# A new order of the engines' queues in six places of a two-block transformer kernel

## The diff under test

The same operations are issued, in another order, in six places. Head: GpSimd rounds the first unit before the second root. Recurrent mixer: casts, gates, exponentials, GELUs and products are reordered on ScalarE and VectorE. Second block's keys and values: the last slab of keys and values and the first compressor unit stand ahead of the rounding of the value sums. Differential end: VectorE reads the last gate products between the variance and the root. Mixed product: `accumulate_last` takes each of its two units, and waits for its left side, when it first needs it, and ScalarE casts one unit earlier. Layer norms: the low half of the first tile's turned input stands ahead of the second tile's last statistics, and the second tile is turned in the middle of a gate tile.

```diff
@@ -551,5 +551,7 @@
             root(0)
-            root(1)
+            pool.wait_ge(sig["zn_dve"], 1)
             pool.wait_ge(raw_landed[0], raw_at[0])
             pool.tensor_copy(whi[0][:, :], raw[0][:, :]).then_inc(sig["rounded_first"], 1)
+            root(1)
             pool.memset(xb[:, :, 0:CONV - 1], 0.0).then_inc(sig["zero_pad"], 1)
@@ -661,5 +663,10 @@
 
+                units_ = []
                 for t in range(NT):
                     for n in range(2):
-                        for x_, (hi, lo, lh, ll, c0) in enumerate(halves):
+                        for x_, (key, lh, ll, c0, there) in enumerate(halves):
+                            if len(units_) == x_:
+                                units_.append(take(key))
+                                pe.wait_ge(*there)
+                            hi, lo = units_[x_]
                             wh, wl = (x[:, :].rearrange("p (k n) -> p k n", n=D) for x in (hi, lo))
@@ -783,3 +790,3 @@
 
-                def gate_tile(b, t):
+                def gate_tile(b, t, aside=None):
 
@@ -788,2 +795,4 @@
                     for k in range(KD):
+                        if k == 4 and aside is not None:
+                            aside()
                         if k % 4 == 0:
@@ -806,4 +815,3 @@
                 gate_tile(0, 0)
-                gate_tile(1, 0)
-                turn_tile(1)
+                gate_tile(1, 0, lambda: turn_tile(1))
                 for b in range(2):
@@ -820,5 +828,4 @@
                     accumulate(5, hi, lo, mh, ml, 2 * ((b - 2) % 4), b == 2, False)
-                last = [(*take(("down", 2, b)), mh, ml, 2 * (b % 4)) for b in (nb - 2, nb - 1)]
-                pe.wait_ge(sig["h_split"], g0 + nb)
-                accumulate_last(last)
+                accumulate_last([(("down", 2, b), mh, ml, 2 * (b % 4), (sig["h_split"], g0 + b + 1))
+                                 for b in (nb - 2, nb - 1)])
 
@@ -1338,5 +1345,3 @@
                 accumulate(4, hi, lo, mh, ml, 2 * u4, u4 == 0, False)
-            last = [(*take(("mix", u4)), mh, ml, 2 * u4) for u4 in (2, 3)]
-            pe.wait_ge(sig["mg_ready"], 8)
-            accumulate_last(last)
+            accumulate_last([(("mix", u4), mh, ml, 2 * u4, (sig["mg_ready"], 2 * u4 + 2)) for u4 in (2, 3)])
             turn_tile(0)
@@ -1571,22 +1576,23 @@
             split_ahead(("y", 3))
-            recurrence_exp(2)
-            product(0)
-            gelu(3)
             gate_group(3)
-            product(1)
+            product(0)
             split_ahead(("y", 4))
+            recurrence_exp(2)
+            product(1)
+            split_ahead(("y", 5))
             recurrence_exp(3)
             product(2)
-            split_ahead(("y", 5))
             recurrence_scan(2)
+            split_ahead(("rnn_out", 0))
             recurrence_scan(3)
+            gelu(3)
             gelu(4)
             gelu(5)
-            for u6 in range(6):
+            split_ahead(("rnn_out", 1))
+            product(3)
+            split_ahead(("rnn_out", 2))
+            product(4)
+            product(5)
+            for u6 in range(3, 6):
                 split_ahead(("rnn_out", u6))
-                if u6 == 0:
-                    product(3)
-                elif u6 == 1:
-                    product(4)
-                    product(5)
 
@@ -1632,2 +1638,3 @@
             keys_T(1, vcmpT[:, 0:2, :], P, 0)
+            kv_slab(3)
             act.wait_ge(sig["sum_v"], 1)
@@ -1636,3 +1643,2 @@
                          work_f[:, half_v * i:half_v * (i + 1)]).then_inc(sig["bv_round"], 1)
-            kv_slab(3)
 
@@ -1855,2 +1861,4 @@
                     split_ahead(("branch", c0, x_))
+                if c0:
+                    split_ahead(("mix", 0))
                 for j in range(4):
@@ -2135,27 +2143,26 @@
             split_ahead(("y", 3))
-            recurrence_exp(2)
+            gate_group(3)
             recurrence_scan(1)
-            take_and_finish(("g", 3))
             product_low(0)
             product(1)
-            gate_group(3)
             split_ahead(("y", 4))
-            product_low(1)
+            recurrence_exp(2)
             product(2)
-            recurrence_exp(3)
+            product_low(1)
             split_ahead(("y", 5))
-            product_low(2)
+            recurrence_exp(3)
             recurrence_scan(2)
-            for u6 in range(6):
+            product_low(2)
+            split_ahead(("rnn_out", 0))
+            product(3)
+            recurrence_scan(3)
+            split_ahead(("rnn_out", 1))
+            product_low(3)
+            product(4)
+            product(5)
+            split_ahead(("rnn_out", 2))
+            product_low(4)
+            product_low(5)
+            for u6 in range(3, 6):
                 split_ahead(("rnn_out", u6), 1 if u6 == 5 else 2)
-                if u6 == 0:
-                    recurrence_scan(3)
-                    product(3)
-                elif u6 == 1:
-                    product_low(3)
-                    product(4)
-                    product(5)
-                elif u6 == 2:
-                    product_low(4)
-                    product_low(5)
 
@@ -2233,2 +2240,3 @@
             keys_T(1, vcmpT[:, 2:4, :], P, 1)
+            split_ahead(("kv", 3, 0))
             sum_v = work_f[:, 0:n_v].rearrange("p (k g c) -> p g c k", g=G1, c=NC)
@@ -2250,2 +2259,3 @@
                    flat(hth[i][:, :, :])[:, 0:half_v].bitcast(F32), ALU.subtract).then_inc(sig["bv_split"], 1)
+            split_ahead(("hid", 0))
             dve.wait_ge(sig["slab_act"], 2)
@@ -2630,2 +2639,4 @@
                        ALU.add).then_inc(sig["ob_var"], 1)
+                    gates_b((gate2_at[n2 + 1], gate2_end[0])[t])
                     dve.wait_ge(sig["ob_rstd"], t + 1)
@@ -2640,3 +2651,3 @@
                     softmax2(i)
-                if i - 1 in gate2_at:
+                if i - 1 in gate2_at and i < n2 + 2:
                     gates_b(gate2_at[i - 1])
@@ -2655,5 +2666,4 @@
                        ALU.subtract).then_inc(sig["a_split"], 1)
-            for c in gate2_end:
-                split_ahead(("gates2", c // 2))
-                gates_b(c)
+            gates_b(gate2_end[1])
+            split_ahead(("gates2", gate2_end[1] // 2))
 
@@ -2697,2 +2707,4 @@
                     add_half(acc, t, n, ALPHA).then_inc(sig["added"], 1)
+                    if n and between is not None:
+                        between()
                     dve.wait_ge(sig["added"], 4 * acc + 2 * t + n + 1)
@@ -2703,4 +2715,2 @@
                 ts(stat[:, 4 + t:5 + t], mv[:, t, 1:2], EPS2, None, ALU.add).then_inc(sig["stat_done"], 1)
-                if between is not None:
-                    between()
                 if t == 0:
```

More of the change, by code:

```diff
@@ L1571, in scalar_program @@
             split_ahead(("y", 3))
+            gate_group(3)
+            product(0)
+            split_ahead(("y", 4))
             recurrence_exp(2)
-            product(0)
-            gelu(3)
-            gate_group(3)
             product(1)
-            split_ahead(("y", 4))
+            split_ahead(("y", 5))
             recurrence_exp(3)
             product(2)
-            split_ahead(("y", 5))
             recurrence_scan(2)
+            split_ahead(("rnn_out", 0))
             recurrence_scan(3)
+            gelu(3)
             gelu(4)
             gelu(5)
-            for u6 in range(6):
-                split_ahead(("rnn_out", u6))
-                if u6 == 0:
-                    product(3)
-                elif u6 == 1:
-                    product(4)
-                    product(5)
+            split_ahead(("rnn_out", 1))
[4 more added lines that the diff above has]
+            for u6 in range(3, 6):
+                split_ahead(("rnn_out", u6))
             transition(0, 0, "g01")
@@ L2135, in vector_program @@
             split_ahead(("y", 3))
-            recurrence_exp(2)
+            gate_group(3)
             recurrence_scan(1)
-            take_and_finish(("g", 3))
             product_low(0)
             product(1)
-            gate_group(3)
             split_ahead(("y", 4))
+            recurrence_exp(2)
+            product(2)
             product_low(1)
-            product(2)
+            split_ahead(("y", 5))
             recurrence_exp(3)
-            split_ahead(("y", 5))
+            recurrence_scan(2)
             product_low(2)
-            recurrence_scan(2)
-            for u6 in range(6):
-                split_ahead(("rnn_out", u6), 1 if u6 == 5 else 2)
-                if u6 == 0:
-                    recurrence_scan(3)
-                    product(3)
-                elif u6 == 1:
-                    product_low(3)
-                    product(4)
-                    product(5)
-                elif u6 == 2:
-                    product_low(4)
-                    product_low(5)
+            split_ahead(("rnn_out", 0))
[9 more added lines that the diff above has]
+            for u6 in range(3, 6):
```

(1 more changed line is left out.)

## The program it belongs to

```python
def rglru_mixer(h, w_in, conv_w, conv_b, w_ra, b_ra, w_ix, b_ix, lam, w_out):   # recurrent mixer
    u = h @ w_in
    xb, yb = u[..., :D_RNN], u[..., D_RNN:]
    y = jax.nn.gelu(yb)
    xc = lax.conv_general_dilated(
...
    r = jax.nn.sigmoid(jnp.einsum('bsni,nij->bsnj', xg, w_ra) + b_ra).reshape(B, S, D_RNN)
    i = jax.nn.sigmoid(jnp.einsum('bsni,nij->bsnj', xg, w_ix) + b_ix).reshape(B, S, D_RNN)
    log_a = -RGLRU_C * r.astype(jnp.float32) * jax.nn.softplus(-lam.astype(jnp.float32))
    a = jnp.exp(log_a)
    mult = jnp.sqrt(-jnp.expm1(2.0 * log_a))
    bx = mult * (i * xc).astype(jnp.float32)
...
    return (rec * y) @ w_out            # rec: h_t = a_t h_(t-1) + bx_t

def shared_kv(h, kv_norm_g, kv_w, cmp_pos_k, cmp_w1_k, cmp_w2_k, cmp_pos_v, cmp_w1_v, cmp_w2_v):
    hn = rmsnorm(h, kv_norm_g)
    kv = hn @ kv_w
...
    kc = compress_blocks(k_cmp, cmp_pos_k, cmp_w1_k, cmp_w2_k)   # gelu((blocks + pos) @ w1) @ w2
    vc = compress_blocks(v_cmp, cmp_pos_v, cmp_w1_v, cmp_w2_v)

def second_block(x, ...):
        proj = jnp.einsum("bsd,dn->bsn", u, w_in[l])
        q_a, k_a, v_a, q_b, k_b, v_b, g = jnp.split(proj, splits, axis=-1)
...                                     # o_a: attention with a bias; o_b: differential attention, rms_norm
        gates = jax.nn.sigmoid(g + b_gate[l])
        g_a, g_b = jnp.split(gates, 2, axis=-1)
        merged = (g_a * jnp.einsum("bsk,kd->bsd", o_a, w_branch_a[l])
                  + g_b * jnp.einsum("bsk,kd->bsd", o_b, w_branch_b[l]))
        mix = jnp.einsum("bsd,de->bse", merged, w_out[l])
        x = layer_norm(DEEPNORM_ALPHA * x + mix, ln1_g[l], ln1_b[l])
        h = jnp.square(jax.nn.relu(jnp.einsum("bsd,df->bsf", x, w_ff1[l])))
        ff = jnp.einsum("bsf,fd->bsd", h, w_ff2[l])
        x = layer_norm(DEEPNORM_ALPHA * x + ff, ln2_g[l], ln2_b[l])
```

## The kernel as it stood

| what | value |
|---|---|
| time, median of 3 runs | 1124.83 us (1122.72 to 1128.36) |
| the profiled execution's own time | 1124.38 us |
| its span in the profile | 1122.6 us |
| TensorE (PE) busy | 1075.5 us, 96% of the span |
| weight loads of TensorE (PEld) busy | 977.0 us, 87% |
| VectorE (DVE) busy | 716.4 us, 64% |
| ScalarE (ACT) busy | 566.8 us, 50% |
| mean granted clock of TensorE | 0.994 |
| read from HBM | 181.45 MB, 163 GB/s over the span |

### Profiler output for the unedited kernel

How to read it: one execution, slowest core, us unless ns; L and a number is a source line. 1 busy time by engine, 2 the same in 40 slices (tenths; PEclk the granted TensorE clock), 3 DMA queues, 4 the chain that set the end, 5 groups by cost and what they waited for, 6 DMA issues and landing times.

```text
span 1122.6 us, 17256 instructions
## 1 busy us (share of the span) xinstructions
PE 1075.5 (96%) x7210; PEld 977.0 (87%) x7210; DVE 716.4 (64%) x937; ACT 566.8 (50%) x801; POOL 32.2 (3%) x46
## 2 busy tenths in 40 slices
PE   6998899999999999998999999999999998999997
PEld 5997689999988899776899999998789878899996
DVE  6888756545558766775565555585657686655556
ACT  6899464433446454654543453454456343444441
POOL 1100010000000000000100000000000100000000
PEclk9999999999999899999999999999999999999999
DMA  6654556555545665001476556545343464655541
GB/s 209 205 168 150 170 175 226 183 192 187 187 151 151 172 218 198 1 1 38 135 267 206 194 174 207 188 161 184 113 141 123 155 200 136 223 192 186 195 141 37
DMA packets 127868, 183.61 MB, mean 164 GB/s; under 512 B 7040, under 2 KB 103488, under 8 KB 127664
## 3 DMA queue, kind: packets, MB, share of 16 engines
q1 hardware_dynamic: 126272, 178.08, 48.3%
q0 software_dynamic: 1232, 4.08, 1.3%
q10 hardware_dynamic: 288, 0.36, 0.1%
HBM read 181.45 MB, written 1.05 MB: 163 GB/s over the span
## 4 chain that ended last, share of the span: by engine, by line
PE 58%; DVE 6%; ACT 1%; issue 1%; POOL 0%; DVEq 0%; ACTq 0%
PE bank L608 55%; PE bank L611 3%; DVE wlo L1895 2%; DVE xres L1901 1%; ACT whi L1364 1%; DVE work L1895 1%; DVE work L1901 0%; DVE bn L2699 0%; DVE xtl L1895 0%; DVE ob L1895 0%; DVE o L1895 0%; DVE bank L1895 0%; POOL sub_stat L595 0%; DVE pT L2419 0%; DVE ml L1901 0%
## 5 line engine op out<-in xcount | busy, mean ns | idle before, releaser
L1895 DVE TENSOR_TENSOR wlo<-raw,whi 128x2048 fp32r<-128x2048 f32 (+2 forms) x173 | 389.3, 2256 | 226.5 <-ACT whi L1364 226.1
L1364 ACT CAST whi<-raw 128x2048 fp32r<-128x2048 f32 (+4 forms) x172 | 322.0, 1879 | 169.1 <-PE bank L608 169.1
L608 PE MATMUL bank<-xth,whi 128*128 128x256 f32 x1280 | 360.1, 282 | 5.3 <-DVE wlo L1895 2.9
L608 PE MATMUL bank<-xtl,whi 128*128 128x256 f32 x1280 | 357.3, 280 | 0.0
L608 PE MATMUL bank<-xth,wlo 128*128 128x256 f32 x1280 | 355.5, 280 | 0.0
L608 PEld LDWEIGHTS bank<-xth,whi 128*128 128x128 f32 x1280 | 240.6, 189 | 9.1 <-issue 3.6
L608 PEld LDWEIGHTS bank<-xth,wlo 128*128 128x128 f32 x1280 | 242.8, 191 | 0.0
L608 PEld LDWEIGHTS bank<-xtl,whi 128*128 128x128 f32 x1280 | 240.7, 189 | 1.3
L608 PE MATMUL bank<-whi,xth 128*128 128x512 f32 (+2 forms) x208 | 80.1, 395 | 5.7 <-DVE xtl L1895 5.7
L608 PE MATMUL bank<-wlo,xth 128*128 128x512 f32 (+2 forms) x208 | 77.4, 382 | 0.0
L1351 ACT ACTIVATE pb<-bank,nm 128x128 f32<-128x128 f32 (+1 forms) x96 | 39.7, 418 | 70.4 <-DVE nm L2591 31.6
(11 more groups left out here) (277 smaller groups left out, 1456.5 us busy)
## 6 DMA issues: line engine op xcount, KB each, us to landing
raw<-in_ffn_w_gu SPq DMA_DIRECT2D x40, 1024.0 KB, 5.1
raw<-in_w_ff SPq DMA_DIRECT2D x32, 1024.0 KB, 5.2
raw<-in_ffn_w_down SPq DMA_DIRECT2D x22, 1024.0 KB, 5.1
raw<-in_w_in SPq DMA_DIRECT2D x20, 1024.0 KB, 5.1
raw<-in_a_w_in SPq DMA_DIRECT2D x12, 1024.0 KB, 6.3
raw<-in_b_w_q SPq DMA_DIRECT2D x8, 792.0 KB, 5.7
raw<-in_a_w_out SPq DMA_DIRECT2D x6, 1024.0 KB, 4.9
raw<-in_kv_w SPq DMA_DIRECT2D x6, 1024.0 KB, 5.3
```

Source lines behind the costliest of these rows:

```text
L608: return pe.matmul(out_, lhs, rhs, start=start, stop=stop, skip_group_check=True)
L1364: act.copy(hi_of(u)[0:np_, 0:n], raw[u % N_RAW][0:np_, 0:n]).then_inc(sig["rounded"], 1)
L1895: return dve.tensor_tensor(out_, x, y, op)
```

## Timing with the edit

Faster: a run takes 1.5% less time than it did.

| | before | after |
|---|---|---|
| median | 1124.83 us | 1108.24 us (1106.17 to 1109.04) |
| the profiled execution's own time | 1124.38 us | 1109.04 us |
| its span | 1122.6 us | 1107.2 us |
| TensorE busy | 1075.5 us | 1073.6 us |
| ScalarE busy, instructions | 566.8 us, 801 | 563.6 us, 798 |

The ratio of the times is 0.9852, with an interval of 0.9833 to 0.987: the changed kernel is 14.6 to 18.8 us faster. TensorE does the same work, and its idle time fell from 47.1 to 33.6 us: what went is mostly its waiting.

What follows compares the result with a forecast made beforehand. TensorE, busy 96% of the span, sets the end, so only its waiting or slow time can be won. Terms -7 - 2.6 - 1.7 - 1.9 - 2 + 0.5 = -14.7 gave about 1110.5 us; predicted 1111 us, range 1104 to 1119.

Steps and rivals of the forecast that it cites:

- The mixer: Recurrent mixer, 84 to 150 us: reordering leaves about 1 to 2 us of TensorE's waits; counted -7 us.
- The keys and values: First compressor unit: the 2.61 us wait goes, -2.6 us; half of the 3.4 us low-clock loss behind it, -1.7 us.
- The differential end: Differential end: the wait for gT goes with the earlier gate reads; counted -1.9 us.
- the mixed product: Mixed product: gains nothing worth counting.
- the layer norm: Layer norm: the turn inside gate_tile and earlier x3_low hide about 2 of 3.8 us of waits for xtl.
- The head: Kernel's head: GpSimd's copy ahead of root(1) makes the second root wait 1.9 us for its data; counted +0.5 us.

## Review

### Why the forecast of the sum held, and which of its steps missed

The change made the kernel 16.6 us faster at the median, 1124.83 to 1108.24 us, a ratio of 0.9852 (0.9833 to 0.987). Forecast were 1111 us, with 1104 to 1119 us as the range. The main cause is the recurrent mixer's new order: alone in the kernel before it took 1113.49 us, a ratio of 0.9907 (0.9877 to 0.9937), and the first instruction of TensorE behind the mixer came 8.9 us earlier.

1. The mixer, forecast at -7 us: the mechanism held, the term was too small. In the trace the new order gave 8.5 us between 84 and 143 us. TensorE waited there 8.8 us for low halves of weights and for the products' low halves, and 1.7 us after it. The estimate had left 1 to 2 us of waits, which was right, but had priced each removed wait at its recorded length: 7.1 us of them went, and the other 1.4 us stand in no recorded wait. That excess is general in these traces: where a wait of 0.85, 1.00, 2.53 or 2.61 us went elsewhere, TensorE came 1.1, 1.3, 2.8 and 2.8 us earlier. The busy time of the two stretches, from the kernel before and then from the changed one (PE is the first number behind the length, ACT the fourth), shows where:

```profile
84.00:112.00 28.00, 24.37 (x179) 22.20 (x178) 22.50 (x29) 27.82 (x35) 0.00 (x0) 1.00 0.42 150
112.00:140.00 28.00, 22.79 (x96) 17.86 (x97) 20.88 (x20) 13.85 (x12) 0.00 (x0) 1.00 0.52 166
```

```profile
84.00:112.00 28.00, 26.57 (x196) 24.81 (x196) 24.73 (x33) 26.86 (x33) 0.00 (x0) 1.00 0.58 203
112.00:140.00 28.00, 27.65 (x126) 22.47 (x125) 21.97 (x25) 16.35 (x21) 0.00 (x0) 1.00 0.59 189
```

   Up to 112 us ScalarE was the limit: it was busy for 27.82 of 28 us while TensorE waited 3.6 us for low halves of weights, 2.12 us of it at once. The new order not only brings each cast forward, it also groups the functions. The sigmoids of the third and fourth gate groups stand together, as do the two exponentials and the three late GELUs, so that between 84 and 114 us ScalarE loads 4 tables instead of 7. These lines of the kernel before are three of the seven, each at a change of function, and with the change there are 798 instructions on ScalarE in place of 801:

```profile
89.79 1.28 ACT L1351 ACT_TABLE_LOAD   x1
...
93.93 1.28 ACT L1351 ACT_TABLE_LOAD   x1
...
97.64 1.28 ACT L1351 ACT_TABLE_LOAD   x1
```

   Three loads of 1.28 us are 3.8 us of the engine that is the limit there; no run had the grouping without the earlier casts, so their shares aren't known. The Trainium skill, on its page "ScalarE: Activation LUTs" (What ACT_TABLE_LOAD costs), puts a load at about 1283 ns plus a drain; the trace agrees on the load, and a drain of its own isn't seen in it: the load at 89.79 us starts within 0.02 us of the end of the cast ahead of it, and the exponential follows at 91.08 us.

   Behind 112 us ScalarE was busy for only 13.85 of 28 us, and 5.2 of the 8.8 us of waits stand here: 1.31, 3.04 and 0.85 us. The longest comes from a chain of handovers. A product on VectorE (xb) stood late in its queue, behind a split and a scan; ScalarE sat idle for it, then cast it and the next unit; VectorE then sat idle for that cast before it could make the low halves, and TensorE waited for the last of them. These lines are the kernel before, then the changed one, where the product stands ahead of the scan:

```profile
122.40 0.62 ACT L1545 CAST ch<-xb 128x512 fp32r<-128x512 f32 x1 [5.70 <-DVE xb L1895]
...
124.86 2.29 DVE L1895 TENSOR_TENSOR wlo<-raw,whi 128x2048 fp32r<-128x2048 f32 x1 [2.49 <-ACT whi L1364]
127.07 0.69 DVE L1895 TENSOR_TENSOR cl<-xb,ch 128x512 fp32r<-128x512 f32 x1
...
127.90 0.71 PE L608 MATMUL bank<-whi,ch 128*128 128x512 f32 x2 [3.04 <-DVE cl L1895]
```

```profile
114.98 0.69 DVE L1903 TENSOR_TENSOR xb<-xb,rr 128x512 f32<-128x512 f32 x1
...
116.56 1.86 DVE L2101 TENSOR_TENSOR_SCAN rr<-xc,ii 128x256 f32<-128x256 f32 x3
...
121.35 0.70 PE L610 MATMUL bank<-whi,ch 128*128 128x512 f32 x2 [0.35 <-DVE cl L1903]
```

2. The keys and values, forecast at -2.6 us for the wait and -1.7 us for half of the low clock behind it: right in size, for a reason only half right. The wait of 2.61 us went and the clock there rose from 0.58 to 1.00, 5.8 us together at that place. But 1.4 us were lost again behind the next small wait, 0.87 us for qT near 431 us, where the clock was 0.79 over 8 us; the kernel before had that wait at full clock. Net that is -4.4 us, and the new order of the keys and values alone gave 3.9 us at the median (ratio 0.9964, 0.9949 to 0.998). So part of the low clock moved on, though not always: behind the wait for qT it stood in four of the five traced kernels with this order, and not in the fifth (the changed kernel with the mixed product's part undone), whose clock was 1.00 there; in the three with the old order it stood in none.

3. The differential end, forecast at -1.9 us: 2.7 us in the trace. Reading the gate products while the root is awaited removed both waits of TensorE (0.85 and 1.00 us), and the matmuls behind them start 1.1 and 1.3 us earlier. The remaining 0.3 us lie ahead of the two waits and their cause is open; no run had this part by itself.

4. The mixed product, forecast at nothing, and the layer norm, forecast at -2 us: the step that failed is the first. The waits of this stretch were read from their sums. So a wait of 2.53 us for the last unit of the mixed product was overlooked, and 0.70 us of the 3.8 us for turned inputs (xtl), which stand ahead of the mixed product and stayed, were put down to the norm. Taking each unit when it is first needed does remove the 2.53 us, and TensorE comes to the norm 1.9 us earlier than it would have. It gains next to nothing by that. VectorE, busy in the changed kernel for 9.79 of the 10 us from 910 to 920 us, sets when the norm's output is ready, so the wait moves there, and a low clock came behind it: 0.66 over 10 us in the changed kernel, 3.4 us lost, at a place that ran at 1.00 before (0.83 and 1.7 us lost in two other traces with the same mixed product).

   That part alone left the time where it was (ratio 1.0008, 0.9986 to 1.003), and undone in the changed kernel it left the clock at 1.00 there and the time the same (1107.73 against 1108.24 us; its trace lost 2.2 us more to a longer low clock near 510 us, far from the edit). In that trace the stretch from 905 to 960 us was 2.1 us shorter than in the kernel before, which is the forecast of -2 us for the norm; with both parts, in the changed kernel, it was 0.3 us shorter. So the mixed product's part, forecast at nothing, cost 1.8 us there (0.6 to 0.7 us in two other comparisons of traces, whose low clock was shorter), though it gave 0.35 us at the last product of the kernel. The norm's own part earned its term: without it 4.2 us of waits for the turned input stand in place of 1.95 us, and the median was 1111.31 us. Up to the last matmul both parts together gave 0.7 us (-1.9 + 1.2).

5. The head, forecast at +0.5 us: at the second tile it costs 0.7 us in the change's own trace and in the two others with the new head, beyond what later inputs cost, and 0.9 us with them against the changed kernel with the head's old order. By 84 us the changed kernel is 0.9 us behind the kernel before, but kernels that share its old head differ by more than that at this place (from 0.3 us ahead to 2.0 us behind), so that what it costs the whole kernel isn't shown. VectorE's scaling does drop from 2.16 to 0.49 us, but the root ahead of it comes 2.3 us later (12.08 against 9.78 us), since GpSimd waits first for data that land at 10.2 us and then copies for 1.89 us. On the scaling beside the copy, the Trainium skill, page "SBUF — State Buffer" (Who interferes with whom), says that VectorE, in its modes that use both ports, and GpSimd share a port pair which the one that issues first holds for a whole instruction; the trace agrees, the scaling that was issued behind the copy took 2.16 us and ended 0.35 us behind the copy's end.

In the trace the terms were -8.5, -4.4, -2.7 and -0.7 us and +0.9 us up to 84 us, -15.4 us in all. Against the forecast the errors were -1.5 us at the mixer, -0.1 us at the keys and values, -0.8 us at the differential end, +1.3 us at the mixed product and norm and +0.4 us ahead of the mixer, so that the sum of -14.7 us was met within 1 us partly because they cancel, and that was luck. The sum itself gives 1110.1 us from 1124.83 us; the forecast had it as 1110.5 and then 1111 us.

### What to carry to other kernels

Where two engines prepare operands for TensorE in program order, look for the stretch in which the preparing engine is busy throughout; there, move the next operand ahead of work whose result is needed later; grouping activation functions to save table loads goes with it, though its own share wasn't measured. Where no engine is busy throughout and TensorE still waits, look for a handover to and fro between the two preparing engines, and move up the operation that starts it. In this kernel the two together gave 8.5 us. Removing a wait ahead of a chain that another engine sets gained nothing here (ratio 1.0008): look first at what the freed engine will wait for next. And put an engine that does something short and critical ahead of its wait for a large transfer, even if the transfer seems to be due: here the turning behind it began 0.9 us earlier that way.

### What the runs showed of the hardware

- The low level of TensorE's clock (1.2 of 2.4 GHz, 0.5 in the rows) is not tied to the longest wait. Waits of 2.6 us at the compressor had it behind them in all three kernels in which they stood (the kernel before, the mixer alone, the mixed product alone), but 3.4 us were lost in the first and 1.7 us in the other two. The mixer's wait of 3.04 us had 1.00 behind it in the kernel before; with the keys' order changed it was 3.05 us and had 0.79 over 8 us behind it. A wait of 0.87 us near 431 us had it behind it in the changed kernel, and 1.00 in the kernel before and in the changed kernel with the mixed product's part undone.
- Behind the layer norm it came in all four kernels with the new mixed product (the changed one, the same with the head's old order or with the norms' old order, and the mixed product's part alone) and in none of the four without it. That is one execution each, and at other places the low clock came and went over the same program, so that the mixed product's part isn't shown to bring it. What decides is open; no run here varied TensorE's activity by itself.
- Executions of one kernel differ by it. Of 34 executions of the kernel before, those with a mean granted clock of 0.997 had spans of 1118.6 and 1120.1 us, and those with 0.984 had 1129.8 and 1129.9 us.
- Each removed wait was worth 0.1 to 0.3 us more than its recorded length (2.61 us gave 2.8 us, 0.85 us gave 1.1 us), and 1.7 to 3.4 us less when a low clock came behind the next wait: price a wait of 1 to 3 us of TensorE with that uncertainty.
